# Samples' cross-attention with stationary queries in four column groups, early gates split by GpSimd, attention values on two column halves

**Profiler page.** One profiled execution on the slowest core, in us unless ns is written; L12 is line 12 of the kernel. 1 busy time (PEld: TensorE's weight loads), 2 busy tenths in 40 slices (PEclk: granted clock), 3 DMA queues, 4 the chain that ended last, 5 costly groups with the idle time before them and its releaser, 6 DMA issues. The chain is left out here.

```text
span 3236.9 us, 49048 instructions
## 1 busy us (share of the span) xinstructions
PE 2912.6 (90%) x18896; PEld 2600.6 (80%) x18896; DVE 1514.7 (47%) x3248; ACT 887.0 (27%) x1967; POOL 163.4 (5%) x118
## 2 busy tenths in 40 slices
PE   5989979989799788999989899799988978799997
PEld 3977767876698688999979677687767968799997
DVE  4345547767353325553243455576663331455523
ACT  1133326520122122222221333355001320322221
POOL 1000000000002012000020000000000110300001
PEclk8979999988699667999989799899888985799998
DMA  5331226533244011333332322455232340133331
GB/s 164 100 112 56 69 84 188 174 105 89 68 123 169 27 46 53 92 92 92 93 82 75 108 69 58 146 172 181 63 88 89 109 156 0 53 92 92 90 90 56
DMA packets 486397, 312.81 MB, mean 97 GB/s; under 512 B 111703, under 2 KB 464285, under 8 KB 485637
## 3 DMA queue, kind: packets, MB, share of 16 engines
q1 hardware_dynamic: 451604, 301.79, 31.3%
q10 hardware_dynamic: 34560, 7.88, 1.1%
HBM read 290.37 MB, written 28.07 MB: 98 GB/s over the span
## 5 line engine op out<-in xcount | busy, mean ns | idle before, releaser
L336 PE MATMUL pg<-act_hi,w_lo 128*128 128x260 f32 x2304 | 482.8, 292 | 71.5 <-DVE act_lo L427 46.1
L336 PE MATMUL pg<-act_lo,w_hi 128*128 128x260 f32 x2304 | 476.3, 289 | 0.0
L336 PE MATMUL pg<-act_hi,w_hi 128*128 128x260 f32 x2304 | 475.5, 289 | 0.0
L298 DVE TENSOR_TENSOR w_lo<-w_raw,w_hi 128x1024 fp32r<-128x1024 f32 x216 | 266.0, 1232 | 399.5 <-ACT w_hi L290 399.5
L336 PEld LDWEIGHTS pg<-act_hi,w_lo 128*128 128x128 f32 x2304 | 366.3, 195 | 80.6 <-DVE w_lo L298 36.5
L336 PEld LDWEIGHTS pg<-act_lo,w_hi 128*128 128x128 f32 x2304 | 367.6, 195 | 0.0
L336 PEld LDWEIGHTS pg<-act_hi,w_hi 128*128 128x128 f32 x2304 | 367.4, 195 | 0.0
L290 ACT CAST w_hi<-w_raw 128x1024 fp32r<-128x1024 f32 x216 | 225.9, 1046 | 416.1 <-PE pg L336 339.7
L1362 DVE COPY pair<-pg 64x256 f32<-64x256 f32 x512 | 218.5, 427 | 113.3 <-PE pg L1458 62.1
L1458 PE MATMUL pg<-pair,w 128*128 128x256 f32 x1024 | 264.4, 381 | 0.0
L1133 PE MATMUL pg<-act_f,w_raw 128*128 128x260 f32 x1024 | 263.3, 401 | 0.0
(11 more groups left out here) (418 smaller groups left out, 4303.8 us busy)
## 6 DMA issues: line engine op xcount, KB each, us to landing
ring<-in_cache_kv SPq DMA_DIRECT2D x512, 128.0 KB, 2.3
w_raw<-in_w_ffn_in SPq DMA_DIRECT2D x88, 512.0 KB, 3.8
w_raw<-in_w_in SPq DMA_DIRECT2D x80, 512.0 KB, 4.0
cmem<-in_cache_mem SPq DMA_DIRECT2D x16, 1024.0 KB, 12.0
w_raw<-in_w_ffn_out SPq DMA_DIRECT2D x32, 512.0 KB, 3.6
gate_scratch<-z SPq DMA_DIRECT2D x32, 260.0 KB, 2.3
G<-gate_scratch SPq DMA_DIRECT2D x32, 260.0 KB, 5.3
win<-in_cache_win SPq DMA_DIRECT2D x16, 512.0 KB, 5.0
```

What stands on the lines that cost most here:

```text
L298: e.tensor_tensor(w_lo[:, n % 2, :], w_raw[:, v % RING, :], w_hi[:, n % 2, :].bitcast(F32), ALU.subtract).then_inc(w_ready, 1)
L336: mm = e.matmul(pg[:, ts, h, 0:wd], w[:, wk], x[:, k0 + k, at:at + wd], start=first and k == 0 and n == 0, stop=last and k == kn - 1 and n ...
```

**Timings so far.**

- time, median of 2 runs: 3240.85 us (3236.55 to 3245.14)
- the profiled execution's own time: 3238.64 us
- its span: 3236.9 us
- TensorE busy (matmuls; weight loads): 2912.6 us (90%); 2600.6 us
- VectorE, ScalarE, GpSimd busy: 1514.7, 887.0, 163.4 us
- mean granted clock: 0.893
- first layer, 300 to 400 us (prompt attention): TensorE busy, clock: 100.00 us, 1.00
- 1100 to 1200 us (mostly samples' cross-attention): TensorE busy, clock: 89.57 us, 0.60
- TensorE's idle time before the page transposes, waiting for the ring's DMA: 24.5 us
- semaphore clears at L142: 305, of 44 ns each

**Reference program.**

```python
# token mixer: sparse attention, 8 heads of 64 in 2 groups of 4
p = masked_softmax(q @ k.T * scale + rel_bias, mask)     # compressed, selected and window branches
o = gate0 * (p_c @ v_c) + gate1 * (p_s @ v_s) + gate2 * (p_w @ v_w)
# samples read their keys of 4096 past tokens through page_table (32 pages of 128 rows each)
gm = sigmoid(h @ w_mg)                                   # merge gates, 3 x 1024 columns
# cross-attention, 4 heads of 128, 256 memory tokens
def cross_attention(h, mem_kv, w_q, w_o):
    q = (h @ w_q).reshape(B, T, X_HEADS, X_HEAD_DIM)
    logits = einsum('bthd,bmhd->bhtm', q, mem_kv[:, :, 0]) * X_HEAD_DIM ** -0.5
    p = softmax(logits, axis=-1)
    o = einsum('bhtm,bmhd->bthd', p, mem_kv[:, :, 1])
    return o.reshape(B, T, -1) @ w_o
```

**Patch.**

- Samples' cross-attention: the queries (32 columns for each sample and head, all zero but one) are the stationary operand and the turned keys move, each head in a column group of its own; the logits of all samples add up in one tile. The softmax is taken over the free axis. The probabilities are turned, spread into zeroed columns by VectorE and are stationary too; the values move. The result is turned back. GpSimd zeroes the padded tiles.
- The 16 early gate units are split; GpSimd makes both parts; the operand is the split activation, and a quarter is twelve float32r matmuls in place of eight records of float32. Weight loads run two units further ahead. The float32 activation is made in the samples' stage, for the late gates alone.
- The copies of queries and keys with the row halves swapped move from `crossed` to free slots of `z`, so that the activation's low part stays.
- Prompt attention's two value branches go to two column halves, alternating, and VectorE adds them; the samples' selected values alternate between the halves too.
- The page table is loaded once at the start. ScalarE's queue takes half of the first fetch of pages, and TensorE waits for half a ring slot at a time.
- Semaphores are cleared by ranges of neighbouring numbers.

```diff
-                    for s in sems[first:]:
-                        e.sem_clear(s)
+                    nums = sorted(s.num for s in sems[first:])
+                    while nums:
+                        run = 1
+                        while run < len(nums) and nums[run] == nums[0] + run:
+                            run += 1
+                        e.sem_clear(range(nums[0], nums[0] + run))
+                        del nums[:run]
             del sems[first:]
...
-            return not (U_MG <= u < U_WO or U_XKV <= u < U_XQ)
+            return not (U_MG + EARLY <= u < U_WO or U_XKV <= u < U_XQ)
...
+                            for kt in range(t + 1):
+                                for b in range(2):
                                     col = 128 * (3 if b == 0 else 5) + g * HD
-                                    e.matmul(out, nat[:, kt, col:col + HD], pT[:, s, b, kt * P:(kt + 1) * P],
-                                             start=b == 0 and kt == 0, stop=False)
+                                    e.matmul(out if b == 0 else pa[0][x, 0:P], nat[:, kt, col:col + HD], pT[:, s, b, kt * P:(kt + 1) * P],
+                                             start=kt == 0, stop=b == 1 and kt == t, skip_group_check=True)
...
                             if part == 0:
-                                whole(e, v)
+                                e.wait_ge(w_ready, at_ + 1)
                             if late == 0 and u:
                                 e.wait_ge(gate_read, 2 * u + h - 1)
                             for k in range(4 * late, 4 * late + 4):
-                                mm = e.matmul(pg[:, 1, h, 0:HALF], w_raw[:, v % RING, k * P:(k + 1) * P], act_f[:, k, h * HALF:(h + 1) * HALF],
-                                              start=k == 0, stop=k == KC - 1)
+                                for m, (w, x) in enumerate(((w_lo, act_hi), (w_hi, act_lo), (w_hi, act_hi))):
+                                    mm = e.matmul(pg[:, 1, h, 0:HALF], w[:, at_ % 2, k * P:(k + 1) * P], x[:, k, h * HALF:(h + 1) * HALF],
...
-                            e.tensor_copy(oac[r, i, t * P:(t + 1) * P], pa[0][r, 0:P]).then_inc(o_read, 1)
+                            x = slice((1 - g) * HD, (2 - g) * HD)
+                            at_q = slice(t * P, (t + 1) * P)
+                            link(e.tensor_copy(oac[r, i, at_q], pa[0][r, 0:P]))
+                            e.tensor_tensor(oac[r, i, at_q], pa[0][x, 0:P], oac[r, i, at_q], ALU.add).then_inc(o_read, 1)
...
+
+                    @block.gpsimd
+                    def _(e):
+                        for u in range(1, NG):
+                            split_hi(e, vg + u)
+                            split_lo(e, vg + u)
...
+                    _, page = nc.values_load_multi_w_load_instructions(page_row[n:n + 1, 0:16], engines=(e.engine,))
+                    if n >= 2:
+                        e.wait_ge(turned, 8 * n - 8)
+                    for a in which:
+                        e.dma_start(ring[:, n % 2, a, :], A["cache_kv"][L:L + 1, bass.ds(page[a], 1), :, 0:2].rearrange("l o t k g d -> (l o t) (k g d)")
+                                    ).then_inc(got[n % 2][a // 8], 16)
 
...
                     def _(e):
-                        e.dma_start(page_row[:], bass.AP(A["page_table"].tensor, 0, [[2 * P, 1], [1, 2 * P]])).then_inc(pages_in, 16)
-                        e.wait_ge(pages_in, 16)
-                        for n in range(NT):
-                            _, page = nc.values_load_multi_w_load_instructions(page_row[0:1, 16 * n:16 * n + 16], engines=(mybir.EngineType.SP,))
-                            if n >= 2:
-                                e.wait_ge(turned, 8 * n - 8)
-                            for a in range(16):
-                                e.dma_start(ring[:, n % 2, a, :], A["cache_kv"][L:L + 1, bass.ds(page[a], 1), :, 0:2].rearrange("l o t k g d -> (l o t) (k g d)")
-                                            ).then_inc(got[n % 2], 16)
+                        fetch(e, 0, (0, 1, 2, 3, 8, 9, 10, 11))
+                        for n in range(1, NT):
+                            fetch(e, n, range(16))
...
-                                if m % 8 == 0:
-                                    e.wait_ge(got[n % 2], 256 * (n // 2 + 1))
+                                if m % 8 in (0, 2):
+                                    e.wait_ge(got[n % 2][r // 2], 128 * (n // 2 + 1))
...
                             e.wait_ge(q_ev, q + 1)
-                            for g in range(2):
-                                out = pa[0][g * HD:(g + 1) * HD]
-                                for j in range(2):
-                                    b = 2 * q + j
-                                    at_b = slice(b * 4, b * 4 + 4)
-                                    e.matmul(out[:, at_b], nat_new[:, 384 + g * HD:384 + (g + 1) * HD], psT[0:NB, q % 2, 8, j * 8 + g * 4:j * 8 + g * 4 + 4],
-                                             start=q == 0 and j == 0, stop=False, skip_group_check=True)
-                                    for t in range(8):
-                                        rows = sel_rows(t)
-                                        mm = e.matmul(out[:, at_b], sel[0:rows, place[b], t, 1, g * HD:(g + 1) * HD],
-                                                      psT[0:rows, q % 2, t, j * 8 + g * 4:j * 8 + g * 4 + 4], start=False, stop=t == 7, skip_group_check=True)
+                            for j in range(2):
+                                b = 2 * q + j
+                                at_b = slice(b * 4, b * 4 + 4)
+                                for t in (8, 0, 1, 2, 3, 4, 5, 6, 7):
+                                    rows = NB if t == 8 else sel_rows(t)
+                                    for g in range(2):
+                                        val = nat_new[:, 384 + g * HD:384 + (g + 1) * HD] if t == 8 else sel[0:rows, place[b], t, 1, g * HD:(g + 1) * HD]
+                                        mm = e.matmul(pa[0][g * HD:(g + 1) * HD, at_b], val, psT[0:rows, q % 2, t, j * 8 + g * 4:j * 8 + g * 4 + 4],
+                                                      start=q == 0 and j == 0 and t == 8, stop=t == 7, skip_group_check=True)
                             mm.then_inc(q_pv, 1)
...
                     def _(e):
...
                                     keep_half(e, 2 * b + t, c_act, 1)
+                            if (c := at_step(m, 15)) is not None:
...
+                    q_rows = pxT[:, 0].rearrange("p k (h x) -> p (k h) x", h=2)
+                    p_rows = px
+                    px_s, o_s = pxT[:, 1, 0, 0:N_MEM], pxT[:, 1, 1, 0:XD]
+                    mx_s = sb(inner, "mx_s", [P, 3])
...
-                                                      qx[:, h, SEQ + b:SEQ + b + 1], start=True, stop=True)
+                                        mm = e.matmul(pg[32 * h:32 * h + 32, 0, 0, t * P:(t + 1) * P], q_rows[:, h, 32 * b:32 * b + 32],
+                                                      keyT[:, (n - 1) % 2, h * P:(h + 1) * P], start=n == 1, stop=n == N, skip_group_check=True)
                                     mm.then_inc(kt_mm, 1)
-                            e.wait_ge(sx, 1)
-                            e.transpose(pg[0:NB * XH, 0, 1, 0:P], mxc_[:], ident[:]).then_inc(sx, 1)
-                            e.wait_ge(sx, 3)
-                            e.matmul(pg[:, 1, 0, 0:32], ones[0:32, :], dgx[:], start=True, stop=True).then_inc(sx, 1)
-                            e.wait_ge(sx, 6)
+                            e.wait_ge(s_exp, 1)
                             for t in range(2):
-                                mm = e.matmul(pg[:, 1, 0, 32:64], ones[:], lx[:, t, :], start=t == 0, stop=t == 1)
+                                mm = e.transpose(pn[:, 0, t * P:(t + 1) * P], px_s[:, t * P:(t + 1) * P], ident[:])
+                            mm.then_inc(s_tr, 1)
+                            e.wait_ge(s_cp, 1)
                             for b in range(NB):
-                                for h in range(XH):
-                                    for t in range(2):
-                                        mm = e.matmul(pg[:, 1, 1, b * XH + h:b * XH + h + 1], cmem[:, b, t, (XH + h) * XD:(XH + h + 1) * XD],
-                                                      lx[:, t, b * XH + h:b * XH + h + 1], start=t == 0, stop=t == 1)
-                            mm.then_inc(sx, 1)
+                                for t in range(2):
+                                    for h in range(XH):
+                                        mm = e.matmul(pg[32 * h:32 * h + 32, 1, 0, 0:XD], p_rows[:, t, h, 32 * b:32 * b + 32],
+                                                      cmem[:, b, t, (XH + h) * XD:(XH + h + 1) * XD], start=b == 0 and t == 0,
+                                                      stop=b == NB - 1 and t == 1, skip_group_check=True)
+                            mm.then_inc(s_out, 1)
+                            e.wait_ge(s_norm, 1)
```

(86 more changed lines are left out.)

16 lines of the change are left out of this document (5 added, 11 removed).

**Effect.** The kernel now needs 5.7% less time.

| | before | after |
|---|---|---|
| time, median | 3240.85 us | 3054.56 us (3054.20 to 3054.93, 2 runs) |
| ratio to before | | 0.9428, 95% interval 0.9396 to 0.9459 |
| profiled execution's span | 3236.9 us | 3052.4 us |
| mean granted clock | 0.893 | 0.921 |
| TensorE busy (matmuls; loads) | 2912.6; 2600.6 us | 2717.4; 2427.4 us |

What follows compares the result with a forecast made beforehand. TensorE, 90% busy, was taken to bound the kernel; savings of 80 + 35 + 9 + 8 + 12 = 144 us gave 3097 us, between 3045 and 3155, with 0.93 for faster by over 2%.

Steps and rivals of the forecast that it cites:

- Cross-attention: Samples' cross-attention: stationary queries and probabilities over four column groups bring 70 us to about 30 per layer; 80 us saved in all.
- Selected values on alternating halves: Samples' selected values: interleaving them over the column halves saves 8 us.
- Clears: Semaphore clears between phases: 305 clears of 44 ns, 12 us saved.
- Prompt's attention: Prompt attention: split gates and values on two halves save about 35 us per layer, half counted; 35 us in all.
- worst case: Column groups run serially and GpSimd's splits slow VectorE's softmax chain 0.7 us in 64 steps: about 3255 us; slower 0.01.
- Page fetch: Page fetch: starts earlier and is waited for by halves; of 24.5 us idle, 9 saved.
- The rival: Column groups run one after another; cross-attention and values gain nothing; with slowed VectorE about 3255 us; chance of slower 0.01.

**Why the prediction came close, and where its steps missed.**

The change took 186 us off a kernel of 3241 us. The forecast was 144 us less, 3097 us, and the result, 3054.56 us, lies inside its range of 3045 to 3155, 10 us from its fast end. The gain was 42 us larger than forecast, mostly for two small terms of the sum that were sized far too low, the selected values and the clears. The main cause is the samples' cross-attention, which went from 71.8 us in each layer to 28.6 and 26.9, 88.2 us in all. Next come the samples' selected values (42 us), the semaphore clears (about 30), the prompt's attention (28.5) and the start of the page fetch (11.8). These don't add up to 186, because the clears stand in the gaps that end the other stages and are counted there as well.

**Cross-attention: forecast 80 us less, measured 88.2, and half of the reason was missing.** The prediction said that one-column products on 128-column weights cost a load each, and that four column groups with moving keys and values would bring 70 us to about 30. It priced the new products at 0.107 us each, a figure taken where the granted clock was 1.00, and did not say why a load took 0.214 us in this stage: it did not foresee that more than half of the gain would be the clock, and that the new products were granted the higher one was luck. Two runs separate the causes. With all heads in one column group, everything else as in the changed kernel, the stage took 42.6 us in each layer and the kernel 3091.94 us: the groups abreast are worth 29.8 us. With the old products in the kernel before, but moving the same column 96 times, the stage took 46.3 and 45.3 us and the kernel 3188.07 us: 52.0 us were gained with more columns moved and nothing taken away. In that run the granted clock of the key tiles was 1.00, with the same loads; before, it was 0.51 over all but the first two of the tiles. The remaining 6.4 us of the 88.2 lie between these two runs (91.6 and 85.2 us for both layers). So the larger part of the gain is that TensorE runs its key tiles at 2.4 GHz in a stage in which it ran at 1.2 GHz while its weight loads were busy 32.00 of 32.00 us. The Trainium skill ("TensorE: Matmul & The Clock Gate", "What's actually happening") says that activity releases the throttle and that the array's clock follows how busy it has been. Taken as the busy time of the profile, that would give these 32.00 us the full clock; the measured clock over them is 0.51, and the measurement decides.

**Selected values on alternating halves: forecast 8 us, measured 42.** This is the step that failed. The prediction gave this term 8 us without a working. Halving the time of these products, as it did for the prompt's values, would have given it half of 63.5 us. With the old order put back alone the kernel took 3099.10 us, and the stage grew by 21.5 and 20.1 us. These products move four columns on 64 loaded ones, so they are all load, and loads into different column halves run abreast: 36 in 2.27 us where 18 took 2.24 (0.29 and 1.98, where it was 0.28 and 1.96), at a granted clock of 0.50 in both. The eight blocks of them took 30.5 us together and 62.7 with the old order, so 32 of the 42 us are these products; the other 9 are not settled (the old order's stage also had a clock of 0.77 where the new one's had 0.82 and 0.80). The Trainium skill ("TensorE: Matmul & The Clock Gate", "The mechanism") says that a load overlaps running matmuls only where the row group differs. Here all 128 rows (8 for the new token) are loaded in both halves and the time is halved all the same, so the measurement decides.

**Clears: forecast 12 us, measured about 30.** The prediction went by 305 clears of 44 ns, the duration of one instruction. The clears follow one another every 70 ns (69 from 876.1 to 880.9 us), and they stand on the path: with 325 single clears in place of 18 by ranges the kernel took 3086.68 us, 30 to 32 us more, 0.10 us each. The duration of an instruction was taken for its pace; the part of the 0.10 us above the 0.07 stays open.

**Prompt's attention: forecast 35 us, measured 28.5; the size nearly right, one of its two reasons wrong.** The prediction counted on shorter values and on split gates, halved because the softmax chain lies close behind. Values on two halves do what was said: their loads went from 1.72 to 0.85 us at the widest step, and on one half again the kernel took 14 us more, 3068.29. The split of the gates gives nothing beside them: with the gates in plain float32 the kernel took 3054.63 us, the same. The stage tells how the parts stand to each other: 233 us before, 223 with the split alone, 217 with the halves alone, 218.5 with both. Two things limit it. The steps wait for the chain of logits, exponentials and normalising once TensorE is ahead of it: in a stretch of 218 us in the first layer TensorE was busy 218.0 us before, 211.3 with the halves alone and 195.9 with both. And GpSimd's cast of the next unit begins when a gate's last product ends, which in every second unit falls on VectorE's normalising of a 512-column step: 1.31 us in place of 0.48 in seven of the eight such steps of a layer (1208 ns in the mean), and TensorE's loads wait 20.2 us a layer for VectorE in place of 6.6. With the values on one half and the same splits, the cast began 0.16 to 0.19 us behind that operation's end, and it took 0.48 us in every such step: the loss hangs on where the two meet in time. The prediction had such a slowing only in its worst case, by 0.7 us in each of 64 steps; it was 0.83 us in 14 of them. It said otherwise that GpSimd has time enough for its split, which it has. The Trainium skill ("SBUF — State Buffer", "Who interferes with whom") says that GpSimd and a VectorE operation in a two-port mode share one pair of ports, which the first takes for its whole instruction. The trace agrees in part: the operation that began 0.01 us behind the cast of 1.04 us lasted 0.83 us longer than alone. Held for the whole cast it would have ended 0.48 us after it, and it ended 0.28 us after. Which ports were in use, no run here shows.

**Page fetch: forecast 9 us, measured 11.8.** TensorE's idle time on the ring's DMA fell from 24.5 to 13.1 us. No run was made of this part alone.

**The rival.** The strongest way to a slower kernel was that column groups run one after another. They run abreast in all three places: eight key-tile loads in 0.16 us over four groups and 0.79 in one, the prompt's sixteen value loads in 0.85 us in place of 1.72, and the selected values' 36 in 2.27.

**What to carry to other kernels.**

Look at the granted clock of a stage before its work is counted: a stage in which every product loads a full weight tile and moves one column can stand at half the clock with its loads fully busy, and moving more columns under the same loads made this one 26 us a layer shorter. Small products that are all load took half the time when neighbours went to different column halves, here with 4 moving columns and with 128. Ask of work handed to an idle GpSimd which VectorE operations it will fall on, and take the pace of a row of instructions from their starts, not from the duration of one.

**What the runs showed of the hardware that was not expected.**

- The granted clock was 0.51 over 32.00 us in which weight loads were busy 32.00 us, with products of one column (at 1.2 GHz); the same loads with 96 moving columns ran at 1.00 and took 21.9 us in place of 36.7.
- Loads of 64 columns into alternating column halves take 2.27 us for 36, where 18 into one half take 2.24; eight loads and products of 32 loaded and 128 moving columns are issued in 0.16 us over four groups and in 0.79 in one.
- A VectorE operation of 0.48 us took 1.31 when it began 0.01 us after a GpSimd cast of 1.04, and 0.48 when the same cast began 0.16 to 0.19 us behind its end.
- A clear of one semaphore lasts 44 ns, comes every 70, and 307 more of them cost 30 to 32 us of the kernel. A clear of a range took 45 to 373 ns.
